# Ten layer norms of a two-part transformer on one core: last products by token block, four down chunks held back, DVE's norm work of both blocks interleaved

## The chip, the cores and the metric

The kernel runs on one core of one Trainium2 chip. The metric is device time in microseconds for the whole program, lower is better. Before the change it was 2502.87 us (median of three executions, 2500.26 to 2504.23). The profile comes from one further execution, which took 2495.48 us. A core has TensorE (PE: matrix products into PSUM, transposes too), VectorE (DVE) and ScalarE (ACT), which work on SBUF and PSUM, GpSimd (POOL), and SyncE (SP), which here only issues the loads of weights. Each engine works through its own list in order and waits on semaphores for the others. PSUM has eight banks of 128 x 512 float32.

## The reference

x has 256 tokens of 1024 features, in float32. Everything is computed in float32 precision.

```python
def layer_norm(x, g, b):
    mu = mean(x, -1); var = mean((x - mu) ** 2, -1)
    return (x - mu) * rsqrt(var + 1e-5) * g + b

# first part, two layers
for i in range(2):
    mix = retention_and_differential_attention(x) if i == 0 else latent_attention_and_gated_linear_attention(x)
    # each: x @ w_in, the mixing itself, concatenated heads @ w_out
    x = layer_norm(ALPHA * x + mix, ...)
    x = layer_norm(ALPHA * x + experts(x), ...)      # 32 experts, two per token
# second part, two layers
for l in range(2):
    x = layer_norm(ALPHA * x + 0.5 * swiglu(x, gate1, up1, down1), ...)   # hidden width 2816
    h = x @ w_in[l]                                  # pooling branch and HGRN2 recurrence
    x = layer_norm(ALPHA * x + mix(h) @ w_out[l], ...)
    x = layer_norm(ALPHA * x + 0.5 * swiglu(x, gate2, up2, down2), ...)
```

That makes ten layer norms: four after a mixer (numbers 0, 2, 5, 8 in the code), two after the experts (1, 3) and four after an FFN (4, 6, 7, 9). Number 9 gives the output.

## The kernel before

**Precision by splitting.** A float32 product is made of three products of rounded operands. For a weight part, ACT writes the high half (`split_act`, L418) and DVE the rest (`split_dve`, L425), each 128 x 1024 values. For x, PE transposes the normalised tokens (`transpose_x_pe`, L453), ACT writes `xT_high` (L468), DVE `xT_low` (L477). A product then is three matmuls per 128 features (`three`, `mm` at L226).

**Tokens.** The 256 tokens are two blocks of 128 (tb = 0, 1). x lies in SBUF by tokens (`x_tok`) and, after the transposes, by features (`xT_high`, `xT_low`). Feature p of the transposed chunk k is feature 8 p + k of x (a stride of 8 in L453), and `rows` (L241) loads the weights to match.

**Weights.** SP loads chunks of 1 MB into a ring of seven slots, in the order of `weight_plan`. A chunk of 256 columns is split in two parts. There are four buffers for split parts (`PARTS = 4`), used in turn in the order of `split_parts`. `plan_parts` (L2336) writes down for each part whose last use its buffer must wait for (`part_before`), and `split_act` waits for it; DVE's half waits for ACT's. For a down chunk of the FFN that is held back, this last use is the last product of the whole FFN:

```python
latest[i] = key[0:3] + (FT - 1,) if key[2] == "down" and key[3] >= FT - FFN_LAG else key
```

**The FFN** (`ffn_pe`, L1429). For each of 22 tiles of the hidden width: gate and up products (24 matmuls each), then the down product of the tile `FFN_LAG` = 2 behind (12 matmuls of 512 columns), summed in four PSUM banks, one for each token block and half of the features. The last two down tiles are held back and done bank by bank, (block 0, half 0), (0, 1), (1, 0), (1, 1), so that each bank is finished at another time. This is called the tail. `ffn_last_dve` (L1515) adds half of a bank to the scaled x in `acc` (L1523), and takes the statistics.

**The mixers' last product** (`out_pe`, L565). Four column chunks c = 0 to 3 of 256, each for block 0 and then block 1. `out_dve` (L603) adds ALPHA x to the result (L599).

**The norm** (`norm_dve`, L639), per block: statistics of two halves (L636), their aggregate (L643), variance plus epsilon (L645), x minus mean times gain (L647, 128 x 1024), POOL's power of -0.5 (L659), scaling and bias (L651, 128 x 1024).

**Order on DVE around a norm** (`dve_program`, L2611). DVE's list is written by hand. After an FFN: the splits of the next stage's first weight parts, then block 0's residuals, statistics and norm, then the same for block 1, then the four splits of x. After a mixer: the split of the router's weights (L425 too) or of the next FFN's first gate and up parts, then block 0's last residual and norm, block 1's, the splits of x. After the experts: both norms, then the first weights' splits, then those of x.

## Time and profile before

| | before |
|---|---|
| median of three executions | 2502.87 us |
| profiled execution | 2495.48 us |
| its span | 2493.6 us |
| mean clock granted to TensorE | 0.937 of 2.4 GHz |
| PE busy | 2196.2 us, 88% |
| DVE busy | 1114.2 us, 45% |
| ACT busy | 756.0 us, 30% |
| POOL busy | 129.5 us, 5% |
| HBM read | 619.51 MB |

A busy share is a mean over stages with different limits: the expert stages are full of loads (420 GB/s), the FFNs are full of PE's work, and in the mixers and norms engines wait for each other. Wherever PE stands, the list of waits says what ended each wait.

### The profile page before, as it was taken

Reading aid. Unit: us, or ns where it says so; the run is one execution under the profiler, and the core shown is the slowest. Engines: PE = TensorE matmul, PEld = TensorE weight load, DVE = VectorE, ACT = ScalarE, POOL = GpSimd, SP = SyncE. Lnnn points to the kernel's source line nnn. Section 1 sums busy time; section 2 is a strip of 40 time slices with the busy share of each in tenths; the row PEclk is TensorE's granted clock in tenths of the full one; section 3 lists DMA queues with packets and bytes.
Section 4 is the critical chain, followed back from the end, with each engine's and each line's share of the span. In section 5 each row is a group of like instructions: output and inputs, shape, how many; then the busy total and the mean of one; then the engine's idle time right before and its main releaser. Section 6 shows DMA issues by size and latency. Waiting matters only on the chain. (4 is left out here: it accounts for less than half of the span.)

```text
span 2493.6 us, 32257 instructions
## 1 busy us (share of the span) xinstructions
PE 2196.2 (88%) x13426; PEld 1637.8 (66%) x13426; DVE 1114.2 (45%) x1590; ACT 756.0 (30%) x1154; POOL 129.5 (5%) x110
## 2 busy tenths in 40 slices
PE   7978998888696789988886999878998999778998
PEld 7864443333386744433342999777997998777997
DVE  4662211112358622111123555576556555576555
ACT  3432111111142221111111444453443444553443
POOL 0010000000002200000000000031000000031000
PEclk9988999999895789999998999888998999888999
DMA  9447999999770379999997755423554565323551
GB/s 296 132 155 313 420 420 421 420 420 421 285 230 18 144 309 420 420 420 420 421 420 287 273 185 187 135 68 114 191 198 155 171 203 186 119 68 102 197 168 58
DMA packets 231549, 622.79 MB, mean 250 GB/s; under 512 B 15456, under 2 KB 166944, under 8 KB 182112
## 3 DMA queue, kind: packets, MB, share of 16 engines
q1 hardware_dynamic: 225952, 604.99, 64.0%
q0 software_dynamic: 3040, 10.78, 1.2%
q10 hardware_dynamic: 2400, 4.83, 0.5%
q8 instruction: 111, 1.82, 0.3%
q14 instruction: 46, 0.38, 0.0%
HBM read 619.51 MB, written 1.05 MB: 249 GB/s over the span
## 5 line engine op out<-in xcount | busy, mean ns | idle before, releaser
L425 DVE TENSOR_TENSOR w_low<-ring,w_high 128x1024 fp32r<-128x1024 f32 x380 | 462.9, 1232 | 394.8 <-ACT w_high L418 394.8
L226 PE MATMUL bank<-xT_high,w_high 128*128 128x256 f32 x1712 | 494.1, 289 | 21.4 <-DVE xT_low L477 13.6
L418 ACT ACTIVATE w_high<-ring 128x1024 fp32r<-128x1024 f32 x380 | 393.7, 1052 | 360.6 <-PE bank L226 321.2
L226 PE MATMUL bank<-xT_low,w_high 128*128 128x256 f32 x1712 | 491.5, 287 | 0.0
L226 PE MATMUL bank<-xT_high,w_low 128*128 128x256 f32 x1712 | 490.9, 287 | 0.0
L1294 PE MATMUL bank<-ring,arena 128*64 128x512 f32 x1344 | 341.7, 595 | 32.2 <-DMA ring<-in_moe_w_up 10.6
L226 PEld LDWEIGHTS bank<-xT_high,w_high 128*128 128x128 f32 x1712 | 335.9, 196 | 28.9 <-DVE xT_low L477 14.7
L226 PEld LDWEIGHTS bank<-xT_low,w_high 128*128 128x128 f32 x1712 | 336.1, 196 | 3.1
L226 PEld LDWEIGHTS bank<-xT_high,w_low 128*128 128x128 f32 x1712 | 335.6, 196 | 0.0
L1294 PE MATMUL bank<-w_parts,arena 128*64 128x512 f32 x768 | 258.2, 594 | 20.5 <-DMA w_parts<-in_moe_w_up 7.9
L1294 PEld LDWEIGHTS bank<-ring,arena 128*64 128x64 f32 x1344 | 110.0, 137 | 249.3 <-issue 235.9
L1395 DVE SCALAR_TENSOR_TENSOR arena<-arena,bank 128x512 f32<-128x512 f32 x32 | 23.9, 747 | 461.2 <-PE bank L1294 461.2
L226 PE MATMUL bank<-w_high,xT_high 128*128 128x256 f32 x640 | 191.1, 299 | 2.8 <-DVE xT_low L477 1.5
L226 PE MATMUL bank<-w_low,xT_high 128*128 128x256 f32 x640 | 187.6, 293 | 0.0
L226 PE MATMUL bank<-w_high,xT_low 128*128 128x256 f32 x640 | 186.9, 292 | 0.0
L1294 PEld LDWEIGHTS bank<-w_parts,arena 128*64 128x64 f32 x768 | 79.7, 137 | 131.1 <-issue 131.1
L1408 DVE TENSOR_TENSOR arena_rounded<-bank,arena_rounded 128x512 fp32r<-128x512 f32 x64 | 41.2, 686 | 222.7 <-ACT arena_rounded L1381 222.7
L1441 PE MATMUL bank<-w_high,hidden_low 128*128 128x512 f32 x352 | 138.7, 394 | 0.0
L1441 PE MATMUL bank<-w_low,hidden_high 128*128 128x512 f32 x352 | 138.4, 393 | 0.0
L1441 PE MATMUL bank<-w_high,hidden_high 128*128 128x512 f32 x352 | 138.2, 393 | 0.0
L226 PEld LDWEIGHTS bank<-w_high,xT_high 128*128 128x128 f32 x640 | 130.2, 203 | 4.8 <-issue 2.4
L226 PEld LDWEIGHTS bank<-w_low,xT_high 128*128 128x128 f32 x640 | 129.9, 203 | 0.1
(268 smaller groups left out, 2785.8 us busy)
## 6 DMA issues: line engine op xcount, KB each, us to landing
ring<-in_moe_w_gate SPq DMA_DIRECT2D x56, 1024.0 KB, 26.4
ring<-in_moe_w_up SPq DMA_DIRECT2D x56, 1024.0 KB, 26.0
ring<-in_moe_w_down SPq DMA_DIRECT2D x56, 1024.0 KB, 26.7
ring<-in_ffn_gate SPq DMA_DIRECT2D x44, 1024.0 KB, 6.1
ring<-in_ffn_up SPq DMA_DIRECT2D x44, 1024.0 KB, 5.7
ring<-in_ffn_down SPq DMA_DIRECT2D x44, 1024.0 KB, 5.7
w_parts<-in_moe_w_down SPq DMA_DIRECT2D x32, 1024.0 KB, 26.6
w_parts<-in_moe_w_gate SPq DMA_DIRECT2D x32, 1024.0 KB, 27.0
```

Source lines behind the costliest of these rows:

```text
L226: ins = e.matmul(out, lhs, rhs, start=first and i == 0, stop=last and i == len(parts) - 1)
L418: e.activation(hi, src, ACT.Copy).then_inc(*S.high.tell(key))
L425: e.tensor_tensor(lo, src, hi.bitcast(F32), ALU.subtract).then_inc(*S.low.tell(key))
L1294: ins = e.matmul(tile[r, :], lhs[:, half * per + kk, r], X.ring.view(chunks[j])[:, kk, BANK * n:BANK * n + BANK], start=half == 0 and kk = ...
L1395: e.scalar_tensor_tensor(out=b.silu, in0=b.silu, scalar=b.weight[:, i:i + 1], in1=X.banks[X.key("h", g)][:, :], op0=ALU.mult, op1=ALU.mult ...
L1408: e.tensor_tensor(b.yl[:, cols], X.banks[X.key("y", g, n)][:, :], b.yh[:, cols].bitcast(F32), ALU.subtract).then_inc(*S.dve_out.tell(X.key ...
L1441: ins = e.matmul(out, lhs, rhs[:, 0, cols], start=g == 0 and j == 0, stop=g == FT - 1 and j == 2)
```

## The change

Five edits, listed as the code has them. `FFN_LAG` goes from 2 to 4: each down product runs four tiles behind, and four down tiles are held for the tail. In `out_pe` the order of the last products becomes c = 0 and 1 as before, then chunk 2 block 0, chunk 3 block 0, chunk 2 block 1, chunk 3 block 1; `out_last_dve` takes chunk 2 as well, per block. The norm is cut in two functions, `norm_centre_dve` and `norm_scale_dve`; the scaling is done in two halves of 512 features, each of which releases its four transposes. DVE's list around a norm interleaves the two blocks and takes the first split of x ahead of block 1's scaling. The transposed chunk k now holds features 128 k to 128 k + 127, so that L453 reads without a stride, and the weights (and the router's) are loaded with `tiled_rows` instead of `rows`; the experts' stay. `plan_parts`, the ACT program and the place of the next weights' splits in DVE's list are not changed.

```diff
-FFN_LAG = 2
+FFN_LAG = 4
...
-                out.append((("ffn", i, name, c), [rows(A[f"ffn{which + 1}_{name}_2"][layer])[:, :, 256 * c:256 * c + 256]], "ffn"))
+                out.append((("ffn", i, name, c), [tiled_rows(A[f"ffn{which + 1}_{name}_2"][layer])[:, :, 256 * c:256 * c + 256]], "ffn"))
...
-    plan = [(("ev_in", 0, c), columns(rows(A["ev_w_in"][0]), c), "split") for c in EV_ORDER]
+    plan = [(("ev_in", 0, c), columns(tiled_rows(A["ev_w_in"][0]), c), "split") for c in EV_ORDER]
...
         for half in range(2):
             view = pairs(k.banks.open(e, B_BANKS, ("xT", n, tb, half))[:, :], 4)
             if n >= 0:
-                e.wait_ge(*S.x_tok[n, tb])
+                e.wait_ge(*S.x_tok[n, tb, half])
             for i in range(4):
-                ins = e.transpose(view[:, i, :], k.x_tok[:, tb, (4 * half + i)::KT], k.ident)
+                ins = e.transpose(view[:, i, :], k.x_tok[:, tb, block(4 * half + i)], k.ident)
             ins.then_inc(*S.turned.tell((n, tb, half)))
 
...
+def x_low_dve(e, k, n, tb, half):
+    S = k.S
+    view, at = x_parts_at(k, n, tb, half)
+    e.wait_ge(*S.x_high[n, tb, half])
+    e.tensor_tensor(k.xl[at], view, k.xh[at].bitcast(F32), ALU.subtract).then_inc(*S.dve_out.tell(("xT", n, tb, half)))
...
 def out_pe(e, k, name, layer, r, mixes):
 
     S = k.S
-    for c in range(4):
+    for c, tb in ((0, 0), (0, 1), (1, 0), (1, 1), (2, 0), (3, 0), (2, 1), (3, 1)):
         key = (name, layer, c)
         if c in (1, 2):
-            bank = k.banks.open(e, A_BANKS, key)
-        for tb in range(NB):
-            if c == 0:
-                bank, c0 = k.banks[key + ("tb", tb)], 0
-            elif c == 3:
-                bank, c0 = k.banks.open(e, B_BANKS, key + ("tb", tb)), 0
-            else:
-                c0 = tb * 256
-            e.wait_ge(*S.low[key + (1,)])
-            e.wait_ge(*S.dve_out[mixes[tb]])
-            parts = []
-            for part in (1 - r,) if c == 0 else (0, 1):
-                _, hi, lo = split_views(k, key + (part,))
-                parts += block_products(k, tb, hi, lo, part * (KT // 2))
-            ins = mm(e, bank[:, c0:c0 + 256], parts, first=c > 0)
-            if c in (0, 3) and tb == 0:
-                ins.then_inc(*S.product.tell(key + ("tb", 0)))
-        ins.then_inc(*S.used.tell(key + (1,)))
+            bank, c0 = k.banks.open(e, A_BANKS, key) if tb == 0 else k.banks[key], tb * 256
+        elif c == 0:
+            bank, c0 = k.banks[key + ("tb", tb)], 0
+        else:
+            bank, c0 = k.banks.open(e, B_BANKS, key + ("tb", tb)), 0
+        e.wait_ge(*S.low[key + (1,)])
+        e.wait_ge(*S.dve_out[mixes[tb]])
+        parts = []
+        for part in (1 - r,) if c == 0 else (0, 1):
+            _, hi, lo = split_views(k, key + (part,))
+            parts += block_products(k, tb, hi, lo, part * (KT // 2))
+        ins = mm(e, bank[:, c0:c0 + 256], parts, first=c > 0)
+        if tb == 1:
+            ins.then_inc(*S.used.tell(key + (1,)))
+        elif c != 1:
+            ins.then_inc(*S.product.tell(key + ("tb", 0)))
...
-        elif c < 3:
+        elif c == 1:
             e.wait_ge(*S.used[key + (1,)])
             residual_dve(e, k, key, slice(0, NB), cols, pairs(k.banks[key][:, :]))
-        if c == 1:
             e.wait_ge(*S.dve_out[key])
             for tb in range(NB):
                 half_stats(e, k, norm, tb, 0)
...
             split_dve(e, k, ("router", 0 if name == "ev_out" else 1))
 
 
-def out_last_dve(e, k, name, layer, norm, tb):
-
-    S = k.S
-    key, cols = (name, layer, 3), slice(768, 1024)
+def out_last_dve(e, k, name, layer, c, tb):
+
+    S = k.S
+    key, cols = (name, layer, c), slice(256 * c, 256 * c + 256)
+    bank, c0 = (k.banks[key], tb * 256) if c == 2 else (k.banks[key + ("tb", tb)], 0)
     e.wait_ge(*(S.product[key + ("tb", 0)] if tb == 0 else S.used[key + (1,)]))
-    residual_dve(e, k, key + ("tb", tb), slice(tb, tb + 1), cols, k.banks[key + ("tb", tb)][:, 0:256].unsqueeze(1))
-    e.wait_ge(*S.dve_out[key + ("tb", tb)])
+    residual_dve(e, k, key if (c, tb) == (2, 1) else key + ("tb", tb), slice(tb, tb + 1), cols, bank[:, c0:c0 + 256].unsqueeze(1))
...
+def norm_scale_dve(e, k, n, tb):
+
+    S = k.S
     e.wait_ge(*S.norm_step[n, tb, "centred"])
     e.wait_ge(*S.rstd[n, tb])
-    e.scalar_tensor_tensor(out=k.x_tok[:, tb, :], in0=k.x_tok[:, tb, :], scalar=k.rstd[:, tb:tb + 1], in1=k.norm_gb[:, 1, :],
-                           op0=ALU.mult, op1=ALU.add).then_inc(*S.x_tok.tell((n, tb)))
+    for half in range(2):
+        cols = slice(BANK * half, BANK * half + BANK)
+        e.scalar_tensor_tensor(out=k.x_tok[:, tb, cols], in0=k.x_tok[:, tb, cols], scalar=k.rstd[:, tb:tb + 1], in1=k.norm_gb[:, 1, cols],
+                               op0=ALU.mult, op1=ALU.add).then_inc(*S.x_tok.tell((n, tb, half)))
...
+def ffn_last_dve(e, k, i, tb, half):
+
+    S = k.S
+    cols = slice(BANK * half, BANK * half + BANK)
+    e.wait_ge(*(S.used["ffn", i, "down", FT - 1] if (tb, half) == (1, 1) else S.ffn_done[i, tb, half]))
+    if tb == 0 and half == 0:
+        e.wait_ge(*S.dve_step["scaled", i, 1])
+    e.scalar_tensor_tensor(out=k.acc[:, tb, cols], in0=k.banks["ffn", i, "out", tb, half][:, :], scalar=0.5, in1=k.acc[:, tb, cols],
+                           op0=ALU.mult, op1=ALU.add).then_inc(*S.dve_out.tell(("ffn", i, "out", tb, half)))
+
+
+def ffn_stats_dve(e, k, i, norm, tb, half):
+    e.wait_ge(*k.S.dve_out["ffn", i, "out", tb, half])
+    half_stats(e, k, norm, tb, half)
...
 def norm_after_mixer_dve(e, k, name, layer, n):
-    for tb in range(NB):
-        out_last_dve(e, k, name, layer, n, tb)
-        half_stats(e, k, n, tb, 1)
-        norm_dve(e, k, n, tb)
+    S = k.S
+    out_last_dve(e, k, name, layer, 2, 0)
+    out_last_dve(e, k, name, layer, 3, 0)
+    e.wait_ge(*S.dve_out[name, layer, 3, "tb", 0])
+    half_stats(e, k, n, 0, 1)
+    norm_centre_dve(e, k, n, 0)
+    out_last_dve(e, k, name, layer, 2, 1)
+    norm_scale_dve(e, k, n, 0)
+    out_last_dve(e, k, name, layer, 3, 1)
+    e.wait_ge(*S.dve_out[name, layer, 3, "tb", 1])
+    half_stats(e, k, n, 1, 1)
+    norm_centre_dve(e, k, n, 1)
+    x_low_dve(e, k, n, 0, 0)
+    norm_scale_dve(e, k, n, 1)
+    x_low_rest_dve(e, k, n)
 
 
 def norm_after_experts_dve(e, k, layer, n):
-    for tb in range(NB):
-        for h in range(2):
-            e.wait_ge(*k.S.dve_out[k.main[layer].key("add", N_PAIRS - 1, 1, 1)])
-            half_stats(e, k, n, tb, h)
-        norm_dve(e, k, n, tb)
+
+    e.wait_ge(*k.S.dve_out[k.main[layer].key("add", N_PAIRS - 1, 1, 1)])
+    half_stats(e, k, n, 0, 0)
+    half_stats(e, k, n, 0, 1)
+    norm_centre_dve(e, k, n, 0)
+    half_stats(e, k, n, 1, 0)
+    norm_scale_dve(e, k, n, 0)
+    half_stats(e, k, n, 1, 1)
+    norm_centre_dve(e, k, n, 1)
+    x_low_dve(e, k, n, 0, 0)
+    norm_scale_dve(e, k, n, 1)
 
 
 def norm_after_ffn_dve(e, k, i, n):
-    for tb in range(NB):
-        ffn_last_dve(e, k, i, n, tb)
-        norm_dve(e, k, n, tb)
+
+    ffn_last_dve(e, k, i, 0, 0)
+    ffn_stats_dve(e, k, i, n, 0, 0)
+    ffn_last_dve(e, k, i, 0, 1)
+    ffn_stats_dve(e, k, i, n, 0, 1)
+    norm_centre_dve(e, k, n, 0)
+    ffn_last_dve(e, k, i, 1, 0)
+    norm_scale_dve(e, k, n, 0)
+    ffn_stats_dve(e, k, i, n, 1, 0)
+    ffn_last_dve(e, k, i, 1, 1)
+    ffn_stats_dve(e, k, i, n, 1, 1)
+    norm_centre_dve(e, k, n, 1)
+    if n + 1 < len(k.norm_rows):
+        x_low_dve(e, k, n, 0, 0)
+    norm_scale_dve(e, k, n, 1)
+
+
+def x_low_rest_dve(e, k, n):
+    x_low_dve(e, k, n, 0, 1)
+    x_low_dve(e, k, n, 1, 0)
+    x_low_dve(e, k, n, 1, 1)
...
             split_chunk(e, k, ("in2", layer, IN2_ORDER[0]), split_dve)
             norm_after_ffn_dve(e, k, i, n + 1)
-            split_x_dve(e, k, n + 1)
+            x_low_rest_dve(e, k, n + 1)
             hgrn_dve(e, k, layer, n + 2)
             ffn_fill(e, k, i + 1, 0, 2, split_dve)
             norm_after_mixer_dve(e, k, "out2", layer, n + 2)
-            split_x_dve(e, k, n + 2)
             ffn_fill(e, k, i + 1, 2, 4, split_dve)
```

DVE's list at the end of the first FFN, before. The first row is the split of down 21 (`ring6`), then comes the hidden tile 21, then the splits of the mixer's `w_in` (`ring0`), and then the norm of block 0.

```order
L425 TENSOR_TENSOR w_low1_54<-ring6,w_high1_50 128x1024 [waits high]
L1506 TENSOR_TENSOR arena<-arena,bank5 128x256 [waits ffn_silu]
L1508 TENSOR_TENSOR hidden_low_59<-arena,hidden_high_58 128x256 [waits ffn_high]
L425 TENSOR_TENSOR w_low2_55<-ring0,w_high2_51 128x1024 [waits high]
L425 TENSOR_TENSOR w_low3_56<-ring0,w_high3_52 128x1024 [waits high]
L1523 SCALAR_TENSOR_TENSOR acc<-bank0,acc 128x512 [waits dve_step,ffn_done]
L1523 SCALAR_TENSOR_TENSOR acc<-bank1,acc 128x512 [waits ffn_done]
L636 BN_STATS bn<-acc 128x6 [waits dve_out] x2
L643 BN_AGGR mv<-bn 128x2 [waits norm_step]
L645 TENSOR_SCALAR var_eps<-mv 128x1 [waits norm_step]
L647 SCALAR_TENSOR_TENSOR x_tok<-acc,mv,norm_gb 128x1024 [waits norm_loaded]
L651 SCALAR_TENSOR_TENSOR x_tok<-x_tok,rstd,norm_gb 128x1024 [waits rstd,norm_step]
```

The same place in the changed kernel:

```order
L1516 TENSOR_TENSOR hidden_low_59<-arena,hidden_high_58 128x256 [waits ffn_high]
L425 TENSOR_TENSOR w_low1_54<-ring6,w_high1_50 128x1024 [waits high]
L425 TENSOR_TENSOR w_low2_55<-ring0,w_high2_51 128x1024 [waits high]
L425 TENSOR_TENSOR w_low3_56<-ring0,w_high3_52 128x1024 [waits high]
L1530 SCALAR_TENSOR_TENSOR acc<-bank0,acc 128x512 [waits dve_step,ffn_done]
L637 BN_STATS bn<-acc 128x6 [waits dve_out]
L1530 SCALAR_TENSOR_TENSOR acc<-bank1,acc 128x512 [waits ffn_done]
L637 BN_STATS bn<-acc 128x6 [waits dve_out]
L644 BN_AGGR mv<-bn 128x2 [waits norm_step]
L646 TENSOR_SCALAR var_eps<-mv 128x1 [waits norm_step]
L648 SCALAR_TENSOR_TENSOR x_tok<-acc,mv,norm_gb 128x1024 [waits norm_loaded]
L1530 SCALAR_TENSOR_TENSOR acc<-bank2,acc 128x512 [waits ffn_done]
```

The split of down 21 (`w_low1_54<-ring6`) stands behind the hidden tile 21 (its last row is the first here) now, no longer ahead of it. The two splits from `ring0` still stand ahead of the norm; their buffers, `w_low2_55` and `w_low3_56`, held "up 21" and "down 19" before and hold down 18 and down 19 of the tail now. Each residual is followed by its own statistics, and block 1's first residual (`bank2`) stands ahead of block 0's scaling, which is two instructions of 512 columns.

DVE's list at the end of the first mixer, before. `w_low0_53<-mixT` is the split of the router's weights, `bank1` chunk 2 of both blocks, `bank6` and `bank7` chunk 3 of block 0 and of block 1.

```order
L599 SCALAR_TENSOR_TENSOR acc<-x_tok,bank1 128x2x256 [waits used]
L425 TENSOR_TENSOR w_low0_53<-mixT,w_high0_49 128x1024 [waits high]
L599 SCALAR_TENSOR_TENSOR acc<-x_tok,bank6 128x256 [waits product]
L636 BN_STATS bn<-acc 128x6 [waits dve_out]
L643 BN_AGGR mv<-bn 128x2 [waits norm_step]
L645 TENSOR_SCALAR var_eps<-mv 128x1 [waits norm_step]
L647 SCALAR_TENSOR_TENSOR x_tok<-acc,mv,norm_gb 128x1024 [waits norm_loaded]
L651 SCALAR_TENSOR_TENSOR x_tok<-x_tok,rstd,norm_gb 128x1024 [waits rstd,norm_step]
L599 SCALAR_TENSOR_TENSOR acc<-x_tok,bank7 128x256 [waits used]
L636 BN_STATS bn<-acc 128x6 [waits dve_out]
```

The same place in the changed kernel:

```order
L425 TENSOR_TENSOR w_low0_53<-mixT,w_high0_49 128x1024 [waits high]
L601 SCALAR_TENSOR_TENSOR acc<-x_tok,bank1 128x256 [waits product]
L601 SCALAR_TENSOR_TENSOR acc<-x_tok,bank6 128x256 [waits product]
L637 BN_STATS bn<-acc 128x6 [waits dve_out]
L644 BN_AGGR mv<-bn 128x2 [waits norm_step]
L646 TENSOR_SCALAR var_eps<-mv 128x1 [waits norm_step]
L648 SCALAR_TENSOR_TENSOR x_tok<-acc,mv,norm_gb 128x1024 [waits norm_loaded]
L601 SCALAR_TENSOR_TENSOR acc<-x_tok,bank1 128x256 [waits used]
L659 SCALAR_TENSOR_TENSOR x_tok<-x_tok,rstd,norm_gb 128x512 [waits rstd,norm_step]
L659 SCALAR_TENSOR_TENSOR x_tok<-x_tok,rstd,norm_gb 128x512
L601 SCALAR_TENSOR_TENSOR acc<-x_tok,bank7 128x256 [waits used]
L637 BN_STATS bn<-acc 128x6 [waits dve_out]
```

The residual of chunk 2, one instruction ahead of the router's split, is two instructions now, both behind it, and the residual of block 1's chunk 2 stands between block 0's two norm steps. The split of the router's weights still goes into the buffer that held chunk 2's first part.

## Rows read from the trace of the kernel before

**Rows 1.** Waits of PE: waited for, us in total, times, longest.
```profile
PE bank L453 <- DVE x_tok L651: 67.6, 18, 10.2
```

**Rows 2.** Windows, first FFN and norm 4: PE busy (x), PEclk, DMA share, GB/s.
```profile
1370.30:1560.10 189.80, 189.77 (x1320) 0.99 0.64 217
1560.10:1562.20 2.10, 0.00 (x0) 1.00 0.71 247
1562.20:1572.10 9.90, 3.89 (x16) 0.51 0.19 50
1572.10:1576.10 4.00, 3.94 (x19) 0.51 0.36 144
```

**Rows 3.** Timeline of DVE, norm 4: start us, us, engine, line, operation, [idle before].
```profile
1556.82 1.28 DVE L1523 SCALAR_TENSOR_TENSOR acc<-bank,acc 128x512 f32<-128x512 f32 x2
...
1565.41 0.15 DVE L645 TENSOR_SCALAR var_eps<-mv 128x1 f32<-128x1 f32 x1
...
1567.28 1.28 DVE L651 SCALAR_TENSOR_TENSOR x_tok<-x_tok,rstd,norm_gb 128x1024 f32<-128x1024 f32 x1 [0.52 <-POOL rstd L659]
...
1571.32 0.69 DVE L477 TENSOR_TENSOR xT_low<-bank,xT_high 128x512 fp32r<-128x512 f32 x1 [0.16 <-ACT xT_high L468]
```

**Rows 4.** Timeline of PE, norm 4, block 1's transposes and the next product.
```profile
1568.71 1.95 PE L453 MATMUL bank<-tables,x_tok 128*128 128x128 f32 x8 [3.87 <-DVE x_tok L651]
1572.16 0.55 PE L226 MATMUL bank<-xT_high,w_high 128*128 128x256 f32 x1 [1.50 <-DVE xT_low L477]
```

**Rows 5.** Timeline of all engines, one round before the first FFN's end.
```profile
1545.79 0.28 PE L226 MATMUL bank<-xT_high,w_high 128*128 128x256 f32 x1
...
1546.28 1.04 ACT L418 ACTIVATE w_high<-ring 128x1024 fp32r<-128x1024 f32 x1
...
1547.36 1.23 DVE L425 TENSOR_TENSOR w_low<-ring,w_high 128x1024 fp32r<-128x1024 f32 x1 [0.52 <-ACT w_high L418]
```

**Rows 6.** Timelines of DVE and, last row, of PE, first mixer's end.
```profile
165.75 0.69 DVE L599 SCALAR_TENSOR_TENSOR acc<-x_tok,bank 128x512 f32<-128x512 f32 x1 [2.24 <-PE bank L226]
...
167.68 2.34 DVE L425 TENSOR_TENSOR w_low<-ring,w_high 128x1024 fp32r<-128x1024 f32 x2
171.51 0.69 DVE L599 SCALAR_TENSOR_TENSOR acc<-x_tok,bank 128x512 f32<-128x512 f32 x1 [1.49 <-PE bank L226]
172.69 1.23 DVE L425 TENSOR_TENSOR w_low<-mixT,w_high 128x1024 fp32r<-128x1024 f32 x1 [0.48 <-ACT w_high L418]
174.39 0.42 DVE L599 SCALAR_TENSOR_TENSOR acc<-x_tok,bank 128x256 f32<-128x256 f32 x1 [0.48 <-PE bank L226]
...
187.06 0.55 PE L226 MATMUL bank<-xT_high,w_high 128*128 128x256 f32 x1 [1.50 <-DVE xT_low L477]
```

**Rows 7.** Timeline of DVE, third mixer's end (norm 5).
```profile
1709.29 0.69 DVE L599 SCALAR_TENSOR_TENSOR acc<-x_tok,bank 128x512 f32<-128x512 f32 x1 [1.49 <-PE bank L226]
1710.44 2.36 DVE L425 TENSOR_TENSOR w_low<-ring,w_high 128x1024 fp32r<-128x1024 f32 x2 [0.47 <-ACT w_high L418]
```

**Rows 8.** Timelines of ACT and PE, after the experts (norms 1 and 3).
```profile
677.27 2.00 ACT L418 ACTIVATE w_high<-ring 128x1024 fp32r<-128x1024 f32 x2 [14.93 <-DMA ring<-in_od_w_in]
...
683.17 0.55 PE L226 MATMUL bank<-w_high,xT_high 128*128 128x256 f32 x1 [1.52 <-DVE xT_low L477]
...
1365.45 1.06 ACT L418 ACTIVATE w_high<-ring 128x1024 fp32r<-128x1024 f32 x1 [2.08 <-DMA ring<-in_ffn_up]
...
1370.30 0.55 PE L226 MATMUL bank<-xT_high,w_high 128*128 128x256 f32 x1 [3.05 <-DVE xT_low L477]
```

**Rows 9.** Timeline of DVE, its last instruction (norm 9).
```profile
2489.14 1.28 DVE L651 SCALAR_TENSOR_TENSOR x_tok<-x_tok,rstd,norm_gb 128x1024 f32<-128x1024 f32 x1 [0.87 <-POOL rstd L659]
```

**Rows 10.** DMA issues: count, KB each, median us to landing.
```profile
ring<-in_w_in SPq DMA_DIRECT2D x20, 1024.0 KB, 5.8
...
ring<-in_w_out SPq DMA_DIRECT2D x8, 1024.0 KB, 5.2
```

**Rows 11.** Timeline of PE, transposes without a stride at half clock.
```profile
2258.89 1.09 PE L691 MATMUL bank<-tables,acc 128*128 128x128 f32 x4 [3.33 <-DVE acc L1779]
```

41 lines of the change are left out of this document (13 added, 28 removed).

## The prediction

> **What bounds the kernel now.** I read the waits of TensorE first, then the windows around one norm, then the timelines of DVE, ACT and PE at each kind of norm, and last the wait keys that the planner writes for the four split buffers. TensorE's dearest wait is its transposes of x, which wait for the last step of a layer norm [rows 1]: 18 waits, 67.6 us. Inside an FFN there is nothing to win: between 1370.3 and 1560.1 PE is busy 189.77 of 189.80 us [rows 2]. So this change can act only where the network has a layer norm, ten times: after the four mixers, the two expert stages and the four FFNs. In each, PE stands until DVE has normalised both blocks, PE has transposed them and ACT and DVE have split the result. The reader is to see in [rows 3, 4] how this runs for the first FFN: PE ends at 1560.1, but DVE took its first product from PSUM at 1556.82 already, since the split weights of the next product were finished by then; block 1 is scaled by 1568.56 (1567.28 + 1.28), PE goes on at 1572.16. From DVE's first step to the last scaling it is 11.7 us, from there to PE 3.6 us, and PE stands 12.1 us. What matters is therefore when DVE may begin its closing sequence, and whether something in its queue stands ahead of it.
>
> **The FFN's tail, four chunks held back.** PE's work stays the same; 24 matmuls of 512 columns move from the loop to the tail. But there are four split buffers, and the plan keeps a held down chunk's buffer until the last product of the FFN. With two held, the next weights' two parts take the buffers of "up 21" and "down 19", free before the tail. With four held all four buffers are taken, and both parts wait for the tail's very end. DVE's queue has these two splits ahead of the whole norm, so every step of block 0's norm waits too, and the longer tail covers nothing.
>
> Three terms for each of the three FFNs that something follows. (a) Before the tail, PE now needs the split of down 21, whose buffer is that of down 17, the last product of the loop. One round earlier in the trace the same pattern stands: the down product ends and the next matmul starts at 1545.79, ACT's split in that slot starts at 1546.28 and DVE's ends at 1548.59 (1547.36 + 1.23) [rows 5]. Down 21 takes this slot, so PE's tail starts 2.9 us after the product before it (2.8 plus 0.1 for the signal). (b) That is a pause of about 2.7 us. When PE stopped at 1560.1 its clock was granted 1.00 until 1562.2 and 0.51 afterwards, and 0.51 for another 4 us after it took up work at 1572.1 [rows 2]. I take it that the tail begins at half speed as well: 4 us at half, 1.9 us lost; the other bound is 0. (c) After the tail, ACT and DVE split two parts: where such a pair waits for a product, DVE has it done 3.5 us after the product (1709.29 to 1712.80) [rows 7]. Then the norm of both blocks begins. It was 11.7 us; the new order hides both waits for the root of the variance (0.5 each) but holds one split of x (0.6) and loses the back-to-back pairs, so I take 11.6. From the last scaling to PE it was 3.6 us; with x given out by halves, the transposes of the first half are over when the second half comes, and half of the 1.95 us of the eight transposes goes [rows 4]: 2.8. PE goes on 3.5 + 11.6 + 2.8 = 17.9 us after the tail, and the tail ends 2.9 + 1.9 later. Sum 22.7 against 12.1 before: +10.6 us, three times +31.8. The bounds for one FFN are +8.7 (no fall of the clock) and +12 (all pairs of dependent steps slower). The fourth FFN has nothing to split ahead of the norm; there the long tail does cover block 0. Terms (a) and (b) stand, and about 3.7 us of DVE go: before, block 1 is scaled only when both norms have run in a row, at 2490.4 [rows 9]. +1 us, bounds -1 and +3.
>
> **The mixers' last products by block.** PE now does chunk 2 block 0, chunk 3 block 0, chunk 2 block 1, chunk 3 block 1, each 2.9 us (two from 165.7 to 171.5) [rows 6]. Two things move. Chunk 3's weights are split by 170.0 (167.68 + 2.34), which before was 1.5 us before they were wanted; now they are wanted at 168.6, and PE waits 1.5. And chunk 2's buffer is given back only after chunk 2 block 1, which now has another product ahead of it: 2.9 later. For this buffer waits the router's split (after two mixers) or the next FFN's first two (after the other two), and again they stand in DVE's queue ahead of the norm. Router: chunk 2's end moves from 171.45 to 175.9, its split ends 2.45 us later (171.45 to 173.92) [rows 6], DVE begins the norm at 178.35 instead of 174.39. That is +4.0; the sequence to PE, 12.7 us from 174.39 to 187.06, gets 0.3 shorter by the same gains and losses as above: +3.7. FFN weights: chunk 2's end plus 3.5, so 1717.1 instead of 1712.8 [rows 7]: +4.4, less 0.3: +4.1. Together 15.7 us, bounds 8 (chunk 3 in time, and PE's block order worth one product) and 20. After the first two follow the experts, whose loads wait for PE's first expert products, so the delay passes through.
>
> **The experts' norms.** DVE has the sums and there is no product to wait for. New is the split of x (first half, block 0) ahead of block 1's scaling. ACT turns to x only after the next stage's first weights, which land after the norm has begun: ACT starts their split at 677.27 and 1365.45 [rows 8]. So DVE, idle on that wait, scales block 1 after it. First: ACT free at 679.3, x high 679.8, x low 680.5, two halves 681.8, two weight splits 684.0, x low 684.7, PE 684.9 instead of 683.17: +1.7. Second: ACT free at 1366.5, then 0.5, 0.7, 1.3, 2.3 and three splits of x 1.9, PE at 1373.2 instead of 1370.30: +3.0. Together 4.7, bounds 0 and 7.
>
> **Weights by rows p + 128 k.** All projection and FFN weights are read from HBM in another order, in pieces of 1 KB as before. The nearest rows: in_w_in, by eight neighbouring rows, lands in 5.8 us, in_w_out, already in the new order, in 5.2 [rows 10]. Only three stages start on a landing; 0, bounds -2 and +2. The transposes now read x without a stride: strided, eight take 1.95 us [rows 4]; unstrided and at the same clock four take 1.09 [rows 11], which is the same 0.215 us from one to the next with 0.45 at the end. I take 0. The Trainium skill, "SBUF — State Buffer", section "Door 1: The DMA port swizzle", says that reads which leave their 16-byte line each time pay for it, so that float32 may be strided by four at most; the old stride is eight, and by that rule the new reads would be faster. By it, with a transpose at half its 0.215 us, four transposes in nine chains would give back 4 us. The two rows do not agree with it for transposes, and I go by them.
>
> **Sum.** 31.8 + 1 + 15.7 + 4.7 = 53 us. The profiled execution took 2495.5 us, 2.0 of them outside its span of 2493.6, and would take 2548.5; it stands 7.4 below the median of 2502.9. Forecast for the median: 2556 us.
>
> **Rivals.** *The tail stays at full clock.* For it: the pause of about 2.7 us is close to what PE bore at 1.00 after 1560.1; against it: this was over before the transposes came. 1.9 four times less: 2548. *The mixers come out well.* If the buffer's wait is not on the path that I think, regrouping lets block 0's norm start a product early; mixers 0 to -8 instead of 15.7: about 2535. *The cover works, on the other side of no change.* The mechanism: the next weights' splits run before the tail ends, DVE takes each quarter as it comes, and only block 1's last quarter and its norm stand after it: PE goes on 8 us after the tail instead of 12.1, three times, and 2 us are won at each mixer, 1 in the experts: about -22, 2481. It decides at one point, whether the two splits ahead of DVE's norm have a buffer before the tail ends; against it stand the four buffers and the four chunks held. *Stride rule:* 2552, and my forecast otherwise.
>
> **How the numbers follow.** Forecast 0.50 (with 0.05 for the stride rule), full clock in the tail 0.27, mixers well 0.11, something slower yet, by loads or by a longer tail, 0.06, cover works 0.06. The likeliest case has its own range of 2545 to 2568; with the next two cases and their bounds 2526 to 2572. This kernel's runs tell 0.2% (5 us) from no change. Only the cover case and slips of its size are faster: 0.06; 0.02 between; 0.92 slower.
>
> **What would show it.** Right: in the profile after, DVE's first residual of an FFN norm stands some 6 us behind PE's last product of the tail, not ahead of it; PE pauses once, before the tail, with a fall of the clock; PE's gap after an FFN is about 18 us; chunk 3's first matmul in a mixer waits for DVE; DVE begins a mixer's norm 2.5 to 3.5 us after chunk 2's second block; block 1's scaling waits for ACT after the experts. Wrong: a wait of PE inside the FFN loop, another landing time of the weights, or DVE at work on block 0 while the tail runs.

## The result and the profile after

The changed kernel takes 2552.9 us (median of four executions, 2547.7 to 2556.6), the kernel before, run beside it, 2501.6 (2500.3 to 2504.2). The ratio is 1.0207, with a 95% interval of 1.0192 to 1.0222: 51 us, or 2.1%, slower. The forecast was 2556, with a range of 2526 to 2572. The profiled execution of the changed kernel was one of its slower ones, 2556.0 us.

The top of its page (busy time, its share, instructions) and TensorE's granted clock in 40 slices:

```profile
span 2554.1 us, 32277 instructions
...
PE 2212.9 (87%) x13426; PEld 1648.7 (65%) x13426; DVE 1115.9 (44%) x1614; ACT 755.1 (30%) x1154; POOL 129.4 (5%) x110
...
PEclk9988999999895789999998998988998999888999
```

The waits of TensorE, of the same execution (us in total, times, longest):

```profile
PE bank L453 <- DVE x_tok L659: 98.7, 18, 9.9
...
PE bank L1449 <- DVE w_low L425: 11.5, 4, 2.9
```

The first row answers to [rows 1]: the same 18 waits of the transposes for the norm, 98.7 us instead of 67.6. The second is new: once ahead of the tail of each of the four FFNs, 2.9 us each. With it comes a spell of half clock, some 3.3 us in the windows below, and one like it at each of the other three tails.

**The first FFN's end**, which answers to [rows 2]. Windows of the changed kernel (length, then busy time of PE, PEld, DVE, ACT and POOL with counts, PE's granted clock, DMA share, GB/s):

```profile
1560.00:1564.00 4.00, 4.00 (x25) 3.41 (x23) 2.35 (x3) 1.33 (x2) 0.00 (x0) 1.00 0.46 141
1564.00:1568.00 4.00, 1.12 (x4) 0.79 (x3) 1.89 (x3) 1.36 (x2) 0.00 (x0) 0.85 0.40 136
1568.00:1572.00 4.00, 4.00 (x14) 3.14 (x14) 0.00 (x0) 0.00 (x0) 0.00 (x0) 0.73 0.78 261
1572.00:1576.00 4.00, 4.00 (x19) 3.26 (x18) 0.00 (x0) 0.00 (x0) 0.00 (x0) 1.00 0.01 4
1576.00:1580.00 4.00, 3.92 (x17) 2.83 (x16) 0.00 (x0) 0.00 (x0) 0.00 (x0) 1.00 0.00 0
1580.00:1584.00 4.00, 0.00 (x0) 0.00 (x0) 2.90 (x3) 2.00 (x2) 0.00 (x0) 0.98 0.00 0
```

DVE does nothing from 1568 to 1580, while PE works off the tail. These timelines (start, length, engine, line, operation, idle before and its releaser) say why. PE, at the tail's first matmul and its last:

```profile
1567.15 0.76 PE L1449 MATMUL bank<-w_high,hidden_high 128*128 128x512 f32 x1 [2.88 <-DVE w_low L425]
...
1579.53 0.39 PE L1449 MATMUL bank<-w_high,hidden_low 128*128 128x512 f32 x1
```

and DVE, which answers to [rows 3]:

```profile
1581.10 2.36 DVE L425 TENSOR_TENSOR w_low<-ring,w_high 128x1024 fp32r<-128x1024 f32 x2 [14.21 <-ACT w_high L418]
1583.38 0.68 DVE L1530 SCALAR_TENSOR_TENSOR acc<-bank,acc 128x512 f32<-128x512 f32 x1
...
1594.11 1.42 DVE L659 SCALAR_TENSOR_TENSOR x_tok<-x_tok,rstd,norm_gb 128x512 f32<-128x512 f32 x2 [0.28 <-issue]
```

DVE waits 14.2 us for ACT's half of the next weights' split, and ACT has to wait for the tail's end (1579.92), where the buffers come free:

```profile
1580.01 2.00 ACT L418 ACTIVATE w_high<-ring 128x1024 fp32r<-128x1024 f32 x2 [14.38 <-PE bank L1449]
```

Only at 1583.38 does it take the first bank of the tail, which PE had finished 12 us earlier (its first twelve matmuls end at about 1571.4). In [rows 3] this step stood ahead of PE's last product. PE goes on at 1598.45, 18.5 us after the tail, where it was 12.1.

**A mixer's end**, which answers to [rows 6]: PE at chunk 3's first matmul, DVE around it and at the norm.

```profile
174.51 0.36 PE L226 MATMUL bank<-w_high,xT_high 128*128 128x256 f32 x1 [1.53 <-issue]
```

```profile
172.07 2.34 DVE L425 TENSOR_TENSOR w_low<-ring,w_high 128x1024 fp32r<-128x1024 f32 x2
...
181.70 1.23 DVE L425 TENSOR_TENSOR w_low<-mixT,w_high 128x1024 fp32r<-128x1024 f32 x1 [7.29 <-ACT w_high L418]
182.84 0.74 DVE L601 SCALAR_TENSOR_TENSOR acc<-x_tok,bank 128x256 f32<-128x256 f32 x2
```

The profile names no releaser for PE's 1.53 us, but DVE's split of chunk 3 ends at 174.41 and PE starts at 174.51. Then DVE stands 7.3 us before the router's split, because ACT's half waits 8.4 us for chunk 2's last product:

```profile
180.61 1.06 ACT L418 ACTIVATE w_high<-mixT 128x1024 fp32r<-128x1024 f32 x1 [8.40 <-PE bank L226]
```

DVE takes block 0's residuals only at 182.84, 0.5 us before PE's last product ends (183.37), although chunk 3 of block 0 was done 5.8 us before that end.

**After the experts**, which answers to [rows 8]: DVE's split of x ahead of block 1's scaling, at norms 1 and 3.

```profile
687.98 0.69 DVE L475 TENSOR_TENSOR xT_low<-bank,xT_high 128x512 fp32r<-128x512 f32 x1 [1.93 <-ACT xT_high L468]
688.59 1.40 DVE L659 SCALAR_TENSOR_TENSOR x_tok<-x_tok,rstd,norm_gb 128x512 f32<-128x512 f32 x2
...
1379.90 0.69 DVE L475 TENSOR_TENSOR xT_low<-bank,xT_high 128x512 fp32r<-128x512 f32 x1 [4.73 <-ACT xT_high L468]
```

**By stretches.** From one restart of PE after a norm to the next, in the two profiled executions (us; the first stretch from the program's start, the last to its end):

| stretch | before | changed | difference | predicted |
|---|---|---|---|---|
| first mixer | 187.06 | 195.41 | +8.35 | +3.7 |
| experts | 496.11 | 497.60 | +1.5 | +1.7 |
| second mixer | 188.68 | 191.94 | +3.3 | +3.7 |
| experts | 498.45 | 501.17 | +2.7 | +3.0 |
| first FFN | 201.86 | 212.33 | +10.5 | +10.6 |
| third mixer | 153.20 | 159.85 | +6.65 | +4.1 |
| second FFN | 201.82 | 211.88 | +10.1 | +10.6 |
| third FFN | 201.65 | 213.48 | +11.8 | +10.6 |
| fourth mixer | 163.08 | 168.68 | +5.6 | +4.1 |
| last FFN | 201.65 | 201.76 | +0.1 | +1 |

The sum is 60.5, more than the 51 between the medians. What makes the first mixer cost 4.6 us more than predicted is shown further down: the table compares one execution with one, and some of its rows differ by spells of half clock that come and go.

### The profile page after: what moved, and what is told of

It is laid out like the page before. It is cut to its first block and busy times, and to the rows that moved or that the text cites. A ratio compares the mean times of both kernels' runs of the same rounds, so it can differ in the third digit from the quotient of the medians.

```text
span 2554.1 us, 32277 instructions
## 1 busy us (share of the span) xinstructions
PE 2212.9 (87%) x13426; PEld 1648.7 (65%) x13426; DVE 1115.9 (44%) x1614; ACT 755.1 (30%) x1154; POOL 129.4 (5%) x110
## 5 line engine op out<-in xcount | busy, mean ns | idle before, releaser
L1449 PE MATMUL bank<-w_high,hidden_high 128*128 128x512 f32 x352 | 141.2, 401 | 11.5 <-DVE w_low L425 11.5
L226 PEld LDWEIGHTS bank<-w_high,xT_high 128*128 128x128 f32 x640 | 131.1, 205 | 11.3 <-issue 8.7
```

Of the source, the lines that this page charges most:

```text
L226: ins = e.matmul(out, lhs, rhs, start=first and i == 0, stop=last and i == len(parts) - 1)
L1449: ins = e.matmul(out, lhs, rhs[:, 0, cols], start=g == 0 and j == 0, stop=g == FT - 1 and j == 2)
```

## The experiments

Eleven kernels were run. The theory: whatever stands ahead of the norm in DVE's list and waits for a split buffer sets when the norm can begin; four held chunks and the order by block both give these buffers back later. The main rival: the interleaved order itself, or chance, makes the time.

### Undoing or doing one part

**Two chunks held again.** In the changed kernel:

```diff
-FFN_LAG = 4
+FFN_LAG = 2
```

> The changed kernel with two down chunks held back again, all else as changed. Theory (the four held chunks take all four split buffers, so the next weights' splits wait for the tail's end, ahead of the norm): the three FFN sites lose their 10.6 us each and the last one 1, and what the interleaved order hides comes on top, some 0.8 us three times: 2553 - 31.8 - 1 - 2.4, about 2518 us. PE waits for no split ahead of the tail, and DVE's first residual of an FFN norm stands ahead of PE's last product again. Rival (the interleaved order of DVE and the scaling by halves make the FFN sites long, whatever is held): at most 5 us come back, 2548 or more.

Measured: 2517.6 us (2515.8 to 2519.6), 35 us less. The rival falls. PE has no wait ahead of the tail any more, and its gaps after the three FFNs are 11.8, 11.5 and 11.5 us.

**Four chunks held in the kernel before.**

```diff
-FFN_LAG = 2
+FFN_LAG = 4
```

> The kernel before with four down chunks held back, nothing else changed. Theory (buffers): PE stalls 2.9 us ahead of each tail and loses 1.7 at half clock, the two splits stand behind the tail, and DVE's old sequence follows them; three times about +11.4, the last FFN +1: 2502 + 35, about 2537 us. Rival (holding back costs only together with the interleaved order): within 5 us of 2502.

Measured: 2539.7 us (2537.1 to 2539.9), 38 us more than before, ratio 1.0154 [1.0138, 1.0169]. So the held chunks cost this alone, without any interleaving. The gaps are 18.8 us, and this row of its waits is the changed kernel's:

```profile
PE bank L1441 <- DVE w_low L425: 11.5, 4, 2.9
```

**The mixers' products by chunk again.** In the changed kernel, DVE's list untouched:

```diff
-    for c, tb in ((0, 0), (0, 1), (1, 0), (1, 1), (2, 0), (3, 0), (2, 1), (3, 1)):
+    for c, tb in ((0, 0), (0, 1), (1, 0), (1, 1), (2, 0), (2, 1), (3, 0), (3, 1)):
```

> The changed kernel with PE's last products of a mixer in the old order, chunk 2 of both blocks and then chunk 3 of both; DVE's list is as changed. Theory (chunk 3's split is late by 1.5 us, and chunk 2's buffer comes back 2.9 us later, which holds up the splits ahead of the norm): four mixers come back by 3 to 4 us each, 12 to 16 in all: 2553 - 14, about 2539 us. The wait for w_low in the mixers' last products is gone. Rival (what the mixers lost beyond the 15.7 predicted, and most of it, are spells of half clock that have nothing to do with the order): less than 5 us come back, 2548 or more.

Measured: 2535.8 us (2533.6 to 2538.9), 17 us less, a little over the 12 to 16 expected. PE's gaps after the mixers go from 12.0 and 13.2 to 9.3 and 10.3 us (9.4 once). The rival falls. The four waits of 1.5 us are gone from PE's timeline. This and the held chunks are 35 + 17 = 52 us, which is the whole loss; what is left of the change (experts' order, halves, interleaving, layout) adds up to nothing within the spread. It is not nothing piece by piece: in the profile with two chunks held, the two experts' stretches are still 3.6 us longer than before, and the four FFN stretches 2.6 us shorter.

**The layout alone, in the kernel before.**

```diff
-        plan += [(("in2", layer, c), columns(rows(A["w_in_2"][layer]), c), "split") for c in IN2_ORDER]
+        plan += [(("in2", layer, c), columns(tiled_rows(A["w_in_2"][layer]), c), "split") for c in IN2_ORDER]
... (ev_in, od_in, the FFNs' gate and up and the router alike)
-                ins = e.transpose(view[:, i, :], k.x_tok[:, tb, (4 * half + i)::KT], k.ident)
+                ins = e.transpose(view[:, i, :], k.x_tok[:, tb, block(4 * half + i)], k.ident)
```

> The kernel before with the weights by rows p + 128 k and the transposes of x without a stride, nothing else changed. Theory of the prediction (neither the landings nor the transposes change): 2502 within 2 us, four transposes from first start to first start as before, 0.215 us apart at half clock. Rival 1 (reads without a stride are cheaper): about 4 us faster, 2498. Rival 2 (the new order of reads from HBM is slower or faster where a stage starts on a landing): up to 2 us either way, with another landing time than 5.8 us for in_w_in.

Measured: 2501.0 us (2496.9 to 2503.8) against 2501.4, ratio 1.0000 [0.9991, 1.0009]. The gain of 4 us that reads without a stride should have brought is outside this interval. The transposes (count, then min, median and max ns), first of the kernel before, then of this one:

```profile
L453 PE MATMUL bank<-tables,x_tok x160: 273/418/479, 4.8 to 2290.0; 128*128 128x128 f32 x160
```

```profile
L453 PE MATMUL bank<-tables,x_tok x160: 272/421/475, 4.9 to 2298.4; 128*128 128x128 f32 x160
```

418 ns with the stride, 421 without. Most of them ran at half clock; there one starts 0.213 us after the other in both kernels. The loads of w_in land in 5.4 us instead of the 5.8 of [rows 10], the FFN's gate in 5.8 instead of 6.1. The new order need not be the reason: the down chunks, whose order did not change, land in 5.4 instead of 5.7 as well, and od_w_in, whose order did, in 14.8 instead of 13.4. No stage turns any of it into time.

**What this run shows by the way.** Its code is that of the kernel before, apart from the layout, and yet its first mixer ended 4.6 us later (PE's last product at 181.80 instead of 177.23). Windows of the first mixer, of the kernel before, of this one, of the changed kernel, and of the one with the splits late (next experiment), which is the changed kernel's code up to the first FFN:

```profile
72.00:76.00 4.00, 2.73 (x22) 2.52 (x23) 2.96 (x7) 2.25 (x4) 0.00 (x0) 1.00 0.43 148
76.00:80.00 4.00, 4.00 (x35) 4.00 (x35) 2.12 (x2) 0.68 (x1) 0.00 (x0) 1.00 0.15 37
```

```profile
72.00:76.00 4.00, 3.22 (x16) 2.83 (x14) 3.32 (x8) 0.60 (x1) 0.00 (x0) 0.50 0.59 201
76.00:80.00 4.00, 3.31 (x15) 2.93 (x14) 2.00 (x2) 2.49 (x3) 0.00 (x0) 0.50 0.00 0
```

```profile
72.00:76.00 4.00, 3.22 (x15) 2.73 (x13) 3.16 (x7) 0.60 (x1) 0.00 (x0) 0.50 0.58 200
76.00:80.00 4.00, 3.31 (x16) 3.02 (x15) 2.10 (x2) 2.49 (x3) 0.00 (x0) 0.50 0.00 0
```

```profile
72.00:76.00 4.00, 2.85 (x23) 2.65 (x24) 2.95 (x6) 2.25 (x4) 0.00 (x0) 1.00 0.34 118
76.00:80.00 4.00, 4.00 (x35) 4.00 (x35) 2.00 (x2) 0.56 (x1) 0.00 (x0) 1.00 0.21 47
```

Both outcomes occur with both codes: in one execution the granted clock stays at 1.00 (2.4 GHz) behind the short pauses of PE near 70 us, in another it is 0.50 (1.2 GHz) for eight us or more, and the mixer ends about 4.5 us later (178.87 in the fourth kernel, 183.37 in the changed one). The layout is not what decides: the kernel before with four chunks held has the old layout and, up to the first FFN, the same code as the kernel before, and its first mixer ended at 181.82, with the clock at half from 71.8 to 82.0. The profile of before happened to be of the first kind, that of the changed kernel of the second.

### Moving what stands ahead of the norm

**The next weights' splits behind the norm's start, after the FFNs.** In the changed kernel, four chunks still held:

```diff
     norm_centre_dve(e, k, n, 1)
     if n + 1 < len(k.norm_rows):
+        parts[0]()
+    norm_scale_dve(e, k, n, 1)
+    if n + 1 < len(k.norm_rows):
         x_low_dve(e, k, n, 0, 0)
-    norm_scale_dve(e, k, n, 1)
+        x_low_rest_dve(e, k, n)
+        parts[1]()
...
-            split_chunk(e, k, ("in2", layer, IN2_ORDER[0]), split_dve)
-            norm_after_ffn_dve(e, k, i, n + 1)
-            x_low_rest_dve(e, k, n + 1)
+            norm_after_ffn_dve(e, k, i, n + 1, [lambda p=p: split_dve(e, k, ("in2", layer, IN2_ORDER[0], p)) for p in range(2)])
```

`parts` holds the two splits of the next weights. The first split of x moves too, from ahead of block 1's scaling to behind it.

> The changed kernel, four chunks held; after an FFN, DVE's two splits of the next weights no longer stand ahead of the norm: the first stands between the centring and the scaling of block 1, the second behind the last split of x. Theory (what stands ahead in DVE's queue makes term (c)): block 0 is normalised while the tail runs; after the tail DVE has 0.6 + 0.7 + 0.4 + 1.2 for block 1's sum, moments and centring, 1.2 for the split, 1.4 for the scaling and four splits of x: PE goes on 8.6 us after the tail instead of 18.5. Three times -9.9, and the last FFN as it is: 2553 - 30, about 2523 us. The stall of 2.9 us ahead of the tail stays. Rival (DVE's work in a row sets the gap, wherever the two splits stand): gap 15 us or more, 2542 or more.

Measured: 2524.4 us (2520.9 to 2525.9), 28 us less. DVE's timeline:

```profile
1574.65 0.69 DVE L637 BATCH_NORM_STATS2 bn<-acc 128x6 f32<-128x512 f32 x1
1575.32 0.69 DVE L1530 SCALAR_TENSOR_TENSOR acc<-bank,acc 128x512 f32<-128x512 f32 x1
...
1578.28 1.22 DVE L425 TENSOR_TENSOR w_low<-ring,w_high 128x1024 fp32r<-128x1024 f32 x1
1579.41 1.41 DVE L659 SCALAR_TENSOR_TENSOR x_tok<-x_tok,rstd,norm_gb 128x512 f32<-128x512 f32 x2
```

The tail ends at 1575.28. Block 0 is done by then (its scaling ends at 1574.74); only block 1's last quarter is left, and PE goes on 8.5 us after the tail (8.6 expected). The cover works once nothing blocks it. The rival, a gap of 15 us or more, falls. This kernel is slower than before all the same: terms (a) and (b) and the mixers' loss are still there.

**After the mixers as well.** The router's split, or the next FFN's first, goes between centring and scaling of block 1, and chunk 2's blocks go to two PSUM banks:

```diff
-        if c in (1, 2):
+        if c == 1:
             bank, c0 = k.banks.open(e, A_BANKS, key) if tb == 0 else k.banks[key], tb * 256
+        elif c == 2:
+            bank, c0 = k.banks.open(e, A_BANKS, key + ("tb", tb)), 0
...
     norm_centre_dve(e, k, n, 1)
+    first()
+    norm_scale_dve(e, k, n, 1)
     x_low_dve(e, k, n, 0, 0)
-    norm_scale_dve(e, k, n, 1)
     x_low_rest_dve(e, k, n)
+    second()
```

> As the run before it, and after a mixer too the split of the router or of the next FFN's first weights stands between centring and scaling of block 1 (the second one behind the splits of x); the two blocks of chunk 2 go to PSUM banks of their own, since DVE now reads block 0 while PE writes block 1. Theory: DVE begins the norm of block 0 when PE has done chunk 3 of it, 5.8 us before PE's end; PE goes on 8.3 us after its last product at the two mixers ahead of a router (12.0 in the changed kernel) and 7.8 at the two ahead of an FFN (13.2): -18 against the run before, about 2505 us. Rival (DVE's start is not what sets a mixer's gap, the block order is): less than 5 us come back, 2518 or more.

Measured: 2507.6 us (2502.4 to 2513.6, ten executions), 17 us less. The gaps are 8.2 us ahead of a router and 7.8 ahead of an FFN, as expected. The Trainium skill ("PSUM — Partial Sum Buffer", section "PSUM bank collisions raise a hardware error") says that TensorE and VectorE must not use one bank in the same partitions at the same time; no run here shows that, but it is why block 0 of chunk 2 could not be read while PE wrote block 1 beside it. In the changed kernel the split ahead of the norm, which waits for chunk 2's last product, kept the two apart.

**Three chunks held, and PE waits for each held split where it needs it.** In the kernel above:

```diff
-FFN_LAG = 4
+FFN_LAG = 3
...
                 for g in tiles:
+                    if len(tiles) > 1 and tb == 0 and half == 0:
+                        e.wait_ge(*S.low["ffn", i, "down", g])
+                        if g == FT - 1:
+                            e.wait_ge(*S.ffn_low[i, FT - 1])
...
     tail = range(FT - FFN_LAG, FT)
-    for g in tail:
-        e.wait_ge(*S.low["ffn", i, "down", g])
-    e.wait_ge(*S.ffn_low[i, FT - 1])
```

> As the run before it, with three down chunks held back instead of four, and in the first quarter of the tail PE waits for the split of a held chunk just ahead of that chunk instead of for all of them ahead of the tail. Theory: with three held, down 21's split buffer is that of up 21, which is free one product before the tail, so the pause of 2.9 us and the fall of the clock behind it go, four times about 4; block 0's norm is still covered: 2505 - 14, about 2491 us. Rival (the cover of the shorter tail is too small and DVE is late): the gap after the tail is 10 us or more, 2497 or more.

Measured: 2492.4 us (2489.1 to 2494.8), ratio to before 0.9964 [0.9948, 0.9979]: the first that beats it, by 8 us. PE has no wait ahead of the tail, and its clock stays at full there. But the gap after the three FFNs is 9.8 us and not 8.6: the shorter tail covers less of block 0's norm. The rival's 10 us was near.

**Two chunks held, splits late.** In the kernel with the splits late after the FFNs and after the mixers:

```diff
-FFN_LAG = 4
+FFN_LAG = 2
```

> The second kernel of this call with two down chunks held back. Theory: no pause ahead of the tail; of the norm of block 0 only 4.1 us are covered, DVE has 14.7 us of work from then, PE goes on 10.6 us after the tail: the held-2 kernel of the first call (2518) less 18 at the mixers and less 1.2 three times, about 2496 us. Rival (the split behind the norm is late for PE): 2505 or more.

Measured: 2501.8 us (2496.6 to 2502.7, ten executions), the same as before. The gaps after FFNs are 11.2 us (10.6 expected), so six us more than expected are not explained by them (three times 0.6); the rest, some 4 us, is no more than what the first mixer alone can make (4.5 us), but stays open. The rival's 2505 was not reached either. Without a longer tail, the rest of the change with late splits is worth nothing here.

**The pause alone.** In the changed kernel, only the waits by chunk of the edit above, four held:

> The changed kernel, four chunks held; only in the first quarter of the tail PE waits for the split of each held chunk just ahead of its matmuls, instead of for all four ahead of the tail. Theory (terms (a) and (b) of the prediction): PE fills 2.1 us of the 2.9 with nine matmuls, what is left of the pause is 0.8 us, the granted clock stays at 1.00, and an FFN gives back 2.1 + 1.7 = 3.8 us; four times, 2553 - 15, about 2538 us. Rival 1 (the clock falls after the shorter pause too): four times 2.1, about 2545. Rival 2 (the pause was not the split's): 2553.

Measured: 2536.9 us (2534.2 to 2542.5), 16 us less. PE at the wait, and then the windows around it:

```profile
1564.68 0.50 PE L1453 MATMUL bank<-w_high,hidden_high 128*128 128x512 f32 x1 [0.58 <-DVE w_low L425]
```

```profile
1564.00:1565.00 1.00, 0.41 (x2) 0.30 (x2) 0.62 (x1) 0.00 (x0) 0.00 (x0) 1.00 0.00 0
1565.00:1566.00 1.00, 1.00 (x6) 0.82 (x5) 0.00 (x0) 0.00 (x0) 0.00 (x0) 1.00 0.34 40
```

The pause is 0.6 us instead of 2.9, and the clock stays at 1.00 at all four tails. Both rivals fall: terms (a) and (b) were real and, together, of the size put down.

### A better version

**The experts' order of before**, in the three-held kernel:

```diff
     norm_centre_dve(e, k, n, 1)
-    x_low_dve(e, k, n, 0, 0)
     norm_scale_dve(e, k, n, 1)
...
         split_chunk(e, k, od(0), split_dve)
+        x_low_dve(e, k, 1, 0, 0)
         x_low_rest_dve(e, k, 1)
... (the same after the second expert stage)
```

> The three-held kernel of the call before (2492), with the split of x's first half put behind the scaling of block 1 and behind the next weights' splits after the two expert stages, as it was before the change. Theory (that split waits for ACT, which turns to x after the next weights' splits, and holds up the scaling): +1.7 and +3.0 go: 2492 - 4.7, about 2488 us. Rival (block 1's scaling is hidden behind the landing of the next weights anyway): 2492.

Measured: 2491.1 us (2488.9 to 2493.7), 1.3 less than without, with spreads of 5 us. PE's gaps after the experts went from 19.1 to 17.9 us and from 22.9 to 19.8, by 1.2 and 3.1, together 4.4 us, near the 4.7 expected; the medians, of kernels not run beside each other, do not show so much. The mechanism is seen, its worth in the whole is not settled.

**By chunk in the mixers, first split ahead after the FFNs.** In the kernel just shown; in the mixers PE goes back to the order by chunk:

```diff
     out_last_dve(e, k, name, layer, 2, 0)
+    out_last_dve(e, k, name, layer, 2, 1)
+    first()
+    second()
     out_last_dve(e, k, name, layer, 3, 0)
... (the three lines go from their old places; then, after an FFN)
+    if n + 1 < len(k.norm_rows):
+        parts[0]()
     ffn_last_dve(e, k, i, 0, 0)
...
     norm_centre_dve(e, k, n, 1)
-    if n + 1 < len(k.norm_rows):
-        parts[0]()
     norm_scale_dve(e, k, n, 1)
```

> The second kernel of this call with the mixers' last products by chunk again, DVE taking both blocks of chunk 2 and the next splits ahead of the first product of chunk 3, and after an FFN the first of the next weights' splits ahead of the norm, where DVE is idle 1.3 us and its buffer is free before the tail. Theory: the wait of 1.5 us for chunk 3's split goes at four mixers, DVE's closing sequence gets 1.2 us shorter at three FFNs (gap 9.8 to 8.6): 2488 - 6 - 3.6, about 2478 us. Rival (by chunk, block 0's norm is covered by 2.9 us only, and the mixers' gap grows by what the wait gives back): 2484 or more.

Measured: 2485.7 us (2484.4 to 2491.1), ratio 0.9946 [0.9929, 0.9962]: some 14 us faster than before, the best kernel here, but 8 short of the forecast. The rival holds. The mixers' gap is 9.4 and 10.0 us where it was 8.2 and 7.8 with the order by block, which takes back all of the 1.5 us for chunk 3's split. DVE's timeline at the second mixer says why:

```profile
864.32 1.28 DVE L648 SCALAR_TENSOR_TENSOR x_tok<-acc,mv,norm_gb 128x1024 f32<-128x1024 f32 x1
866.11 1.41 DVE L659 SCALAR_TENSOR_TENSOR x_tok<-x_tok,rstd,norm_gb 128x512 f32<-128x512 f32 x2 [0.52 <-POOL rstd L667]
867.44 0.42 DVE L603 SCALAR_TENSOR_TENSOR acc<-x_tok,bank 128x256 f32<-128x256 f32 x1
...
870.72 1.41 DVE L659 SCALAR_TENSOR_TENSOR x_tok<-x_tok,rstd,norm_gb 128x512 f32<-128x512 f32 x2 [0.52 <-POOL rstd L667]
```

DVE waits 0.5 us for the root twice, with nothing to put between, and block 0's scaling ends (867.4) after PE's last product (865.66). The gap after the FFNs is 9.25 us, a gain of 0.5 and not of 1.2. Gaps and waits together explain about 1 us against the kernel just before it, and its profiled execution was even 1 us longer than that one's (2489.9 against 2488.9). The medians differ by 5 us; where the rest comes from is not shown.

## Why the prediction was right, and where it was not

- **The FFNs, +10.6 each: right**, with +10.5, +10.1 and +11.8, and the two experiments on the held chunks give 35 and 38 us for all four. Term (a) is the row of 2.9 us, four times. Term (b) was put at 4 us of half clock; it was some 3.3 us (1564 to 1572 in the windows), and the tail took 12.8 us (1567.15 to 1579.92) where 48 matmuls at the full clock's 0.2325 us, with 0.16 more until the last one ends, take 11.3, so 1.5 were lost instead of 1.9. Term (c) was put at 17.9 us and is 18.5, 18.2 and 18.2.
- **A term that the sum had at no change.** Each FFN stretch begins with PE's restart after a norm, and the half clock behind a restart does not last the same each time. It lasted 3.2, 3.0 and 6.2 us at the start of the three FFN stretches of the changed kernel (1386.12, 1758.30, 1970.18), 4.3, 4.2 and 3.8 in the kernel before (1370.30, 1725.36, 1927.18). Half of each difference is time: -0.6, -0.6 and +1.2 us. The three terms as measured give 10.9, 10.5 and 10.6 us; with this they give 10.3, 9.9 and 11.8, and the stretches show 10.5, 10.1 and 11.8. The last section shows that the length of this half clock does not go with the length of the gap.
- **The last FFN, +1: it was +0.1**, inside its bounds. DVE ends 5.0 us after PE's last product instead of 8.7, which are the 3.7 of the prediction; PE's own part was 0.9 lower.
- **The mixers, 15.7: right in mechanism and size**, once the clock's spells are taken out. (Twice 3.7 and twice 4.1 are 15.6.) Against a kernel whose first mixer had the same spell (four held in the kernel before, 191.64), the changed one is at +3.8 (3.7 predicted); the second is +3.3; going back to the order by chunk gives 17. In the third and fourth, PE's longer gap (2.8) and its wait (1.5) make 4.3, where 4.1 was predicted; the other 2.4 and 1.3 us of the table lie in the mixing ahead of them, whose code did not change and where PE worked 5 and 6 us more at half clock than in the profile of before (32.7 and 38.9 us instead of 27.6 and 32.6). Both waits stand in the rows at 174.51 and 181.70.
- **The experts, +1.7 and +3.0: right**, with +1.5 and +2.7, and the split of x waits for ACT as foretold. Undoing it shortens the gaps by 1.2 and 3.1.
- **Layout, 0: right**, and the Trainium skill's rule on strides ("SBUF — State Buffer", section "Door 1: The DMA port swizzle") does not hold for these transposes: 421 ns without the stride, 418 with it.
- **The profiled time, 2548.5: wrong by 7.5.** The step that failed is an assumption that the sum doesn't state: that a stretch whose code doesn't change takes as long as in the one execution at hand. It was an execution whose first mixer had kept its full clock; 4.6 us of the 7.5 are this. The other 2.9 us are the balance of the table's other rows, with the third and fourth mixers' half clock as the largest part. The forecast of the median added 53 to a median and so was closer, 2556 against 2552.9.
- **A number among the signs was wrong.** DVE's first residual of an FFN norm was said to stand some 6 us behind PE's last product. It stands 3.5 behind (1583.38 to 1579.92), which is what term (c) had used.
- **The rivals.** That the tail stays at full clock is refuted by the windows above. That the cover works is refuted for this kernel by DVE's wait of 14.2 us; the late splits showed that its condition, named in the prediction, was the right one: with nothing ahead of the norm the gap is 8.5 us, where the rival had said 8.

## What to carry to other kernels

Holding work back so that results finish one by one pays only if the consumer's list is free at that time. Before making a tail longer, write down for every step ahead of the consumer which buffer it waits for and when that comes free; and put a wait where the first instruction needs it, since a pause of 2.9 us in a dense stretch costs twice, by itself and by the clock behind it. To judge a sum of some us against one profile, first ask which stretches of it run differently from one execution to the next.
